# Six slots for streamed weight tiles, packed masks, and a head's high key halves copied on the chip instead of loaded twice

## The chip, the cores and the metric

One Trainium2 chip; the kernel runs on 8 of its cores, which execute the same program side by side, each on its own share of the token rows, without exchanging data. The metric is the device time in microseconds of the slowest core. TensorE does the matmuls, VectorE (DVE), ScalarE (ACT) and GpSimd (POOL) the elementwise work; SyncE (SP) and GpSimd issue the DMA transfers, which 16 DMA engines of each core carry out. A core works out of its on-chip memory (SBUF, 128 partitions) and accumulates matmuls in PSUM banks.

## The reference

One layer of a streaming encoder, for a prompt of 2048 tokens and a running stream of 32 new tokens behind 2048 cached ones; width 1024, 8 heads of 64.

```python
h = layer_norm(x)
proj = h @ w_in
x_a, gate_b, gate_c, z_a, q, k, v, f_logit, z_b, merge = split(proj)
u = gate_c * x_a
y_a = gate_b * causal_conv3(u) * silu(z_a)
logf = log_sigmoid(f_logit + b_f); c = cumsum(logf)
logits = (q @ k.T) * 64 ** -0.5 + c[query] - c[key]     # only keys at or before the query
y_b = softmax(logits) @ v * silu(z_b)
g_a, g_b = sigmoid(merge) halves
mixed = g_a * (y_a @ w_proj_a) + g_b * (y_b @ w_proj_b)
y = layer_norm(2 ** 0.25 * x + mixed @ w_out)
```

## The kernel before

Everything is float32. To keep its precision each matmul operand is split into a high half, of the type fp32r, and the rest, the low half; a product is then three matmuls, high by high, low by high and high by low (L634, L635 and L636 in the profile).

Each core first projects all tokens to keys and values, in 8 chunks of two token tiles (until about 233 us), and writes both halves of both to DRAM. Then come 72 weight tiles of 128 columns: `KINDS[m]` for m = 0 to 55, eight of the two mixers' projections and eight of the output projection. Tiles 0 to 31 (`N_PRE` = 32) come before attention: four for the queries, sixteen for the convolution's parts (xa, c, b, za), eight with cached keys of the sample (ck) and four for z_b. Then come 64 attention units `u`, 8 for each head `h`, with the gate tiles (g) and the cached values (cv) woven in, and at the end the output projections and the norm (from about 496 us).

A weight tile is 512 KB. SyncE loads it (`load_w`, L481) into a slot, `raw`; ScalarE splits off the high half (`split_w`, L996, into `w_hi`), VectorE the low half (`low_w`, L1257, into `w_lo`), both two tiles ahead of TensorE. The halves have 3 places (`RING`). The slots are `RAWS` = 5 while tiles 6 to about 30 are loaded, three of their own and two in the room of the values; a slot's next load is issued once VectorE has split what stood in it (`w_lo`). `RAW_OF` says which slot a tile has, and SyncE's loop over m = 2 to 33 issues the load that follows in the slot of tile m, and then whatever the table `beside` names at that m: masks, keys, values. All queues are in order: what stands behind a waiting instruction waits too. At step m VectorE and ScalarE split tile m + 2, then do the extra work of step m, then take what TensorE has made of tile m. The first maxima of the logits, head 0 and 1, are among this extra work (`sb_piece_max`, L1404 and L1407; TensorE's part is L813).

The keys of a head are needed in two forms. `km[h % 3]` (`sb_k_main`) has 64 rows of high halves and rows with the cumulated forget values and ones, set by GpSimd (L1766). `ks[h % 2]` (`sb_k_cross`) has the high halves in rows 0 to 63 and the low halves in rows 64 to 127, so that one matmul over 128 rows gives both cross terms. `load_km` and `load_ks` bring them from DRAM, `load_v` the values (`vv`). SyncE waits in `load_ks(h)` and `load_v(h)` for the readers of head h - 2 (`qk_done`, `pv_done`). In attention `load_km(h + 2)` and `load_ks(h + 1)` come at the first unit of head h, `load_v(h + 1)` at its third. TensorE makes the logits, VectorE the low half of the probabilities (`sb_probs_lo`, L1510). GpSimd's queue has the query moves (`move_q`, L1669 to L1671), the memset L1766, and then by head the rows of maxima (`load_q_rows`) and the spreading of the sums (`spread_sums`).

The two masks of the logits are loaded as float32 at step 5 and cast to bfloat16 by VectorE at step 9 (L1486 to L1488), together with an identity.

## Time and profile before

| | |
|---|---|
| runs, us | 581.33, 574.16, 574.25; median 574.25 |
| profiled execution, us | 575.67; span of its slowest core 573.9 |
| spans of cores 0 to 7, us | 573.9, 563.3, 567.0, 572.8, 567.0, 563.8, 570.3, 562.6 |
| busy on core 0 | TensorE 88%, VectorE 61%, ScalarE 39%, GpSimd 19% |
| moved by DMA on core 0 | 97.16 MB, mean 169 GB/s |

The span runs from the first to the last instruction of a core; the time of an execution is a little longer. The profile shows the slowest core, 0, unless another is named. A wait is idle time of an engine just before an instruction, with what ended it. The granted clock is a share of TensorE's full 2.4 GHz.

### The profile page before, as it was taken

What the parts mean: (1) busy time and instruction counts of PE and PEld (TensorE: products, weight loads), DVE (VectorE), ACT (ScalarE), POOL (GpSimd) and SP (SyncE); (2) the same over time, 40 slices, a digit from 0 to 9 for tenths busy, and PEclk for the clock granted to TensorE, in tenths of its full rate; (3) what the DMA queues carried; (4) which work ended last, traced back from release to release, by engine and by line L of the source; (5) the groups of instructions that cost most, each with busy time, mean ns of one, the idle gap of its engine ahead of it and who ended that gap; (6) DMA issues with size and microseconds to landing.
All of it is one profiled execution on the core that took longest, in us unless ns stands there. A gap on an engine that the chain in (4) does not pass through costs nothing.

```text
span 573.9 us, 10186 instructions; the slowest of 8 cores (562.6 to 573.9 us)
## 1 busy us (share of the span) xinstructions
PE 506.6 (88%) x4012; PEld 482.6 (84%) x4012; DVE 349.4 (61%) x685; ACT 222.6 (39%) x441; POOL 106.7 (19%) x184
## 2 busy tenths in 40 slices
PE   6699999999999899998957879998999996779960
PEld 2699999999999899997956878997999885679960
DVE  4776646665556731577655847563766765579663
ACT  4342213223223231444533366444554564735300
POOL 0422322223222300476000000001111110100004
PEclk9799999999999999999997889998999999879995
DMA  7719596986948439899998582579787996425301
GB/s 227 255 37 166 151 145 165 170 136 124 173 113 117 71 66 182 202 302 236 222 274 254 99 256 75 131 210 254 172 247 208 257 218 247 161 74 184 111 1 75
DMA packets 54900, 97.16 MB, mean 169 GB/s; under 512 B 11330, under 2 KB 37242, under 8 KB 53316
## 3 DMA queue, kind: packets, MB, share of 16 engines
q1 hardware_dynamic: 52516, 93.71, 68.0%
q0 software_dynamic: 2336, 2.80, 2.4%
q8 instruction: 32, 0.52, 0.4%
q14 instruction: 16, 0.13, 0.1%
HBM read 74.91 MB, written 19.72 MB: 165 GB/s over the span
## 4 chain that ended last, share of the span: by engine, by line
PE 65%; DMA 12%; DVE 11%; ACT 6%; issue 2%; POOL 1%; SPq 1%; POOLq 1%; ACTq 0%; DVEq 0%
PE bank L634 18%; PE bank L635 17%; PE bank L636 17%; DMA sb_w_raw<-w_tiles 6%; DMA sb_k_main<-d_forget_prompt 4%; PE bank L647 3%; PE bank L813 2%; PE bank L866 2%; DMA d_values_lo<-sb_v_stage_lo 2%; ACT sb_w_hi L996 2%; DVE sb_w_lo L1257 2%; PE bank L867 2%; DVE sb_x L1239 2%; PE bank L686 1%; DVE sb_x L1233 1%
## 5 line engine op out<-in xcount | busy, mean ns | idle before, releaser
L1257 DVE TENSOR_TENSOR sb_w_lo<-sb_w_raw,sb_w_hi 128x1024 fp32r<-128x1024 f32 x72 | 88.1, 1225 | 51.0 <-ACT sb_w_hi L996 50.7
L996 ACT ACTIVATE sb_w_hi<-sb_w_raw 128x1024 fp32r<-128x1024 f32 x72 | 76.1, 1058 | 57.2 <-PE bank L636 34.2
L634 PE MATMUL bank<-sb_own_h_hi,sb_w_hi 128*128 128x260 f32 (+1 forms) x320 | 95.9, 300 | 1.5 <-DVE sb_w_lo L1257 1.5
L635 PE MATMUL bank<-sb_own_h_lo,sb_w_hi 128*128 128x260 f32 (+1 forms) x320 | 94.3, 295 | 0.0
L636 PE MATMUL bank<-sb_own_h_hi,sb_w_lo 128*128 128x260 f32 (+1 forms) x320 | 94.1, 294 | 0.0
L634 PE MATMUL bank<-sb_wv_hi,sb_h_hi 128*128 128x256 f32 (+3 forms) x272 | 80.0, 294 | 1.4 <-DVE sb_h_lo L1264 1.4
L636 PE MATMUL bank<-sb_wv_hi,sb_h_lo 128*128 128x256 f32 (+3 forms) x272 | 78.2, 287 | 0.0
L635 PE MATMUL bank<-sb_wv_lo,sb_h_hi 128*128 128x256 f32 (+3 forms) x272 | 77.9, 287 | 0.0
L634 PE MATMUL bank<-sb_h_hi,sb_wk_hi 128*128 128x256 f32 (+1 forms) x256 | 72.4, 283 | 1.1 <-DVE sb_k_stage_lo L1276 1.1
L635 PE MATMUL bank<-sb_h_lo,sb_wk_hi 128*128 128x256 f32 (+1 forms) x256 | 73.0, 285 | 0.0
L636 PE MATMUL bank<-sb_h_hi,sb_wk_lo 128*128 128x256 f32 (+1 forms) x256 | 72.6, 284 | 0.0
L635 PEld LDWEIGHTS bank<-sb_own_h_lo,sb_w_hi 128*128 128x128 f32 x320 | 63.2, 197 | 1.9
L634 PEld LDWEIGHTS bank<-sb_own_h_hi,sb_w_hi 128*128 128x128 f32 x320 | 63.2, 198 | 1.9 <-DVE sb_w_lo L1257 1.8
L636 PEld LDWEIGHTS bank<-sb_own_h_hi,sb_w_lo 128*128 128x128 f32 x320 | 63.0, 197 | 0.0
L634 PEld LDWEIGHTS bank<-sb_wv_hi,sb_h_hi 128*128 128x128 f32 (+1 forms) x272 | 51.6, 190 | 2.0 <-DVE sb_h_lo L1264 1.8
L635 PEld LDWEIGHTS bank<-sb_wv_lo,sb_h_hi 128*128 128x128 f32 (+1 forms) x272 | 51.5, 189 | 0.2
L636 PEld LDWEIGHTS bank<-sb_wv_hi,sb_h_lo 128*128 128x128 f32 (+1 forms) x272 | 51.3, 189 | 0.2
L634 PEld LDWEIGHTS bank<-sb_h_hi,sb_wk_hi 128*128 128x128 f32 x256 | 48.6, 190 | 1.2 <-issue 1.2
L635 PEld LDWEIGHTS bank<-sb_h_lo,sb_wk_hi 128*128 128x128 f32 x256 | 48.5, 189 | 0.0
L636 PEld LDWEIGHTS bank<-sb_h_hi,sb_wk_lo 128*128 128x128 f32 x256 | 48.1, 188 | 0.0
L1152 ACT ACTIVATE sb_probs_hi<-bank 128x512 fp32r<-128x512 f32 (+3 forms) x64 | 26.2, 409 | 55.4 <-PE bank L869 55.2
L1028 ACT ACTIVATE sb_v_own<-bank 32x256 f32<-32x256 f32 x34 | 12.8, 377 | 89.8 <-PE bank L636 49.4
(244 smaller groups left out, 1145.1 us busy)
## 6 DMA issues: line engine op xcount, KB each, us to landing
sb_w_raw<-w_tiles SPq DMA_DIRECT2D x75, 512.0 KB, 7.6
sb_x<-x SPq DMA_DIRECT2D x16, 512.0 KB, 6.9
d_values_hi<-sb_v_stage_hi SPq DMA_DIRECT2D x8, 528.0 KB, 8.2
d_values_lo<-sb_v_stage_lo SPq DMA_DIRECT2D x8, 528.0 KB, 11.6
sb_values_hi<-d_values_hi SPq DMA_DIRECT2D x8, 528.0 KB, 9.6
sb_values_lo<-d_values_lo SPq DMA_DIRECT2D x8, 528.0 KB, 10.9
sb_k_main<-d_keys_hi SPq DMA_DIRECT2D x8, 512.0 KB
sb_k_cross<-d_keys_hi SPq DMA_DIRECT2D x8, 512.0 KB, 8.5
```

What stands on the lines that cost most here:

```text
L634: pe.matmul(out, w[0], x[0], start=first, stop=False)
L635: pe.matmul(out, w[0], x[1], start=False, stop=False)
L636: return pe.matmul(out, w[1], x[0], start=False, stop=last)
L647: last = pe.transpose(turn_bank[half][:, k * P:k * P + r], x_sb[t % 3][0:r, (4 * half + k) * P:(4 * half + k + 1) * P], eye[0:r, 0:r])
L813: pe.matmul(max_bank[:, 0:SB], qm[0:HD + 2, h, a * P:(a + 1) * P], km[h % 3][0:HD + 2, c * SB:(c + 1) * SB], start=True, stop=True).then_i ...
L866: pe.matmul(to, km[h % 3][:, cols], qm[:, h, :], start=(b == 0), stop=False, skip_group_check=True)
L867: pe.matmul(to, ks[h % 2][:, cols], qs[:, h, :], start=False, stop=False, skip_group_check=True)
L996: act.activation(to, of[:, :, :], ACT.Copy).then_inc(w_hi, 1)
L1028: act.activation(vown[t % 2][o, half * ATT // 2:(half + 1) * ATT // 2], of[o], ACT.Copy)
L1152: act.activation(high, logit, ACT.Exp).then_inc(p_hi, 1)
L1239: dve.scalar_tensor_tensor(out=xt[r], in0=xt[r], scalar=rstd[r, b:b + 1], in1=shift[r, :], op0=ALU.mult, op1=ALU.add).then_inc(h_done, 1)
L1257: dve.tensor_tensor(lo, raw_of(n)[0][:, :, :], hi.bitcast(F32), ALU.subtract).then_inc(w_lo, 1)
```

## The change

- **Slots.** `RAWS` goes from 5 to 6. The three extra slots lie in the room of the gates instead of the values', and are used through tile 37; the fourth gate's eviction (`j == 3`) therefore waits until tile 37 is split. Tiles 5, 6 and 7 are loaded in the last key/value chunk, between its stores. From step 2 on SyncE then loads tile m + 6, where it was m + 5.
- **Masks.** The host packs both masks and the identity as bfloat16 in one array of 128 x 608 words, loaded with the late constants in chunk 4. The two loads at step 5, the three casts at step 9 and the waits for them go.
- **Keys.** `load_ks` brings the low halves only. GpSimd copies rows 0 to 63 from `km` to `ks` (`copy_k`, 64 x 2048), after `km` has arrived and, from head 2 on, after the logits of head h - 2; TensorE waits for it at a head's first logits (`k_copied`).
- **Places of other loads.** Key rows of head 0 from step 11 to 10, of head 1 from 14 to 16, of head 2 from 22 to 28; key halves of head 0 from 16 to 20, of head 1 from 25 to unit 0; values of head 0 from 18 to 23, of head 1 from 29 to unit 2; the sample's new values from 30 to unit 8.

```diff
-RAWS = RING + 2
-RAW_OF = [m % RING for m in range(2 * RING)]
-RAW_OF += [(m + RING) % RAWS for m in range(N_W) if 2 * RING + m <= 28]
-RAW_OF += [(m + 2) % RING for m in range(len(RAW_OF), N_W)]
+RAWS = 2 * RING
+LAST_SIX = N_PRE + 5
+RAW_OF = [0, 1, 2, 0, 1, 3, 4, 5]
+RAW_OF += [(2, 0, 1, 3, 4, 5)[(m - len(RAW_OF)) % RAWS] for m in range(len(RAW_OF), LAST_SIX + 1)]
+RAW_OF += [(2, 0, 1)[(m - len(RAW_OF)) % RING] for m in range(len(RAW_OF), N_W)]
...
-    raw += [sb(f"w_raw{RING + i}", [P, KT, P], v_at + 4 * NB * HV * x) for i, x in enumerate((1, 3))]
+    raw += [sb(f"w_raw{RING + i}", [P, KT, P], gates_at + 4 * KT * P * (1 + i)) for i in range(RING)]
...
+                (masks_b[:, :].bitcast(F32), masks),
...
+                if c == CHUNKS - 1 and (what, i) in (("k", 1), ("k", 2), ("v", NB)):
+                    sp.wait_ge(turned, 2 * TILES)
+                    load_w(W_KV + 5 + (("k", 1), ("k", 2), ("v", NB)).index((what, i)))
...
         def load_ks(h):
             if h >= 2:
                 sp.wait_ge(qk_done, NG * (h - 1))
-            for i in range(2):
-                sp.dma_start(ks[h % 2][HD * i:HD * i + HD, :].bitcast(F32), kd[i][h * HD:(h + 1) * HD, 0:SEQ])\
-                  .then_inc(ks_in[h % 2], 16)
+            sp.dma_start(ks[h % 2][HD:P, :].bitcast(F32), kd[1][h * HD:(h + 1) * HD, 0:SEQ]).then_inc(ks_in[h % 2], 16)
...
-        beside = {4: lambda: load_new_keys(), 5: lambda: load_masks(), 11: lambda: load_km(0), 14: lambda: load_km(1),
-                  16: lambda: load_ks(0), 18: lambda: load_v(0), 22: lambda: load_km(2), 25: lambda: load_ks(1),
-                  27: lambda: store_conv(), 29: lambda: load_v(1), 30: lambda: load_new_values()}
+        beside = {4: lambda: load_new_keys(), 10: lambda: load_km(0), 16: lambda: load_km(1), 20: lambda: load_ks(0),
+                  23: lambda: load_v(0), 27: lambda: store_conv(), 28: lambda: load_km(2)}
...
-                load_w(W_KV + 2 * RING)
-                load_w(W_KV + 2 * RING + 1)
...
-            if g == 2 and 1 <= h < H - 1:
+            if u == 0:
+                load_ks(1)
+            if g == 2 and h < H - 1:
                 load_v(h + 1)
+            if u == NG:
+                load_new_values()
...
             if g == 0:
-                pe.wait_ge(ks_in[h % 2], 32 * (h // 2 + 1))
+                pe.wait_ge(ks_in[h % 2], 16 * (h // 2 + 1))
+                pe.wait_ge(k_copied, h + 1)
...
+                if j == 3:
+                    act.wait_ge(w_lo, W_DVE + LAST_SIX + 1)
...
-            if m == 9:
-                dve.wait_ge(mask_in, 32)
-                dve.tensor_copy(eye_b[:, :], eye[:, :])
-                dve.tensor_copy(kmask_b[:, :, :], kmask32[:, :, :])
-                dve.tensor_copy(qmask_b[:, :], qmask32[:, :]).then_inc(consts_done, 1)
...
+        def copy_k(h):
+            pool.wait_ge(km_in[h % 3], 32 * (h // 3 + 1))
+            if h >= 2:
+                pool.wait_ge(qk_done, NG * (h - 1))
+            pool.tensor_copy(ks[h % 2][0:HD, :], km[h % 3][0:HD, :].bitcast(F32)).then_inc(k_copied, 1)
...
+        copy_k(0)
         load_q_rows(0)
+        copy_k(1)
         load_q_rows(1)
         for h in range(H):
             if h + 2 < H:
+                copy_k(h + 2)
                 load_q_rows(h + 2)
             spread_sums(h)
```

SyncE's queue in the middle of the 32 tiles, from the key rows of head 1 to the values of head 0, before (a row is a line, a transfer to<-from with its shape, and the semaphores that it waits for; `sb_k_main1` is `km[1]`, `sb_k_cross0` is `ks[0]`, `sb_w_raw2` slot 2):

```order
L567 DMA sb_k_main1_153<-d_keys_hi 64x2048 [waits km_ones]
L568 DMA sb_k_main1_153<-d_forget_prompt 2x16x128
L481 DMA sb_w_raw2_57<-w_tiles 128x1024 [waits w_lo]
L481 DMA sb_w_raw3_161<-w_tiles 128x1024 [waits w_lo]
L576 DMA sb_k_cross0_155<-d_keys_hi 64x2048
L576 DMA sb_k_cross0_155<-d_keys_lo 64x2048
L481 DMA sb_w_raw4_162<-w_tiles 128x1024 [waits w_lo]
L481 DMA sb_w_raw0_55<-w_tiles 128x1024 [waits w_lo]
L583 DMA sb_values_hi0_157<-d_values_hi 128x1056
L583 DMA sb_values_lo0_159<-d_values_lo 128x1056
```

and from the same place after:

```order
L565 DMA sb_k_main1_151<-d_keys_hi 64x2048 [waits km_ones]
L566 DMA sb_k_main1_151<-d_forget_prompt 2x16x128
L480 DMA sb_w_raw3_159<-w_tiles 128x1024 [waits w_lo]
L480 DMA sb_w_raw4_160<-w_tiles 128x1024 [waits w_lo]
L480 DMA sb_w_raw5_161<-w_tiles 128x1024 [waits w_lo]
L480 DMA sb_w_raw2_55<-w_tiles 128x1024 [waits w_lo]
L573 DMA sb_k_cross0_153<-d_keys_lo 64x2048
L480 DMA sb_w_raw0_53<-w_tiles 128x1024 [waits w_lo]
L480 DMA sb_w_raw1_54<-w_tiles 128x1024 [waits w_lo]
L480 DMA sb_w_raw3_159<-w_tiles 128x1024 [waits w_lo]
L579 DMA sb_values_hi0_155<-d_values_hi 128x1056
L579 DMA sb_values_lo0_157<-d_values_lo 128x1056
```

Two weight tiles stood between the key rows of head 1 and the key halves of head 0, and four stand there now; the key halves are one transfer where there were two, and three tiles follow ahead of the values, where there were two.

VectorE at step 9, between the low half of tile 11 and the convolution's operations, before:

```order
L1257 TENSOR_TENSOR sb_w_lo_63<-sb_w_raw_161,sb_w_hi_60 128x1024 [waits w_hi]
L1486 CAST sb_eye_b<-sb_eye 128x128 [waits mask_in]
L1487 CAST sb_key_mask_b<-sb_key_mask_171 128x64
L1488 CAST sb_query_mask_b<-sb_query_mask_170 128x1024
L1443 TENSOR_TENSOR sb_u_halo<-bank,sb_x_a 128x34 [waits u_step,xa_done,tile_done]
L1444 TENSOR_TENSOR sb_u<-bank,sb_x_a 128x4
L1445 TENSOR_TENSOR sb_u<-bank,sb_x_a 128x16x16
L1448 TENSOR_TENSOR sb_u_halo<-sb_u_halo,sb_halo_keep 128x34 [waits u_step]
```

and after:

```order
L1254 TENSOR_TENSOR sb_w_lo_61<-sb_w_raw_159,sb_w_hi_58 128x1024 [waits w_hi]
L1440 TENSOR_TENSOR sb_u_halo<-bank,sb_x_a 128x34 [waits u_step,xa_done,tile_done]
L1441 TENSOR_TENSOR sb_u<-bank,sb_x_a 128x4
L1442 TENSOR_TENSOR sb_u<-bank,sb_x_a 128x16x16
L1445 TENSOR_TENSOR sb_u_halo<-sb_u_halo,sb_halo_keep 128x34 [waits u_step]
L1447 TENSOR_TENSOR sb_u<-sb_u_halo,sb_halo_state 128x16x2 [waits u_step]
L1448 TENSOR_TENSOR sb_u<-sb_u_halo,sb_halo_state 128x2
```

The three casts of the identity and the masks, and with them the wait for their loads, no longer stand between the tile and the convolution.

GpSimd's queue behind the memset of the forget rows, before (`sb_neg_rows` are the maxima for a head's extra query rows, `d_sums` the sums of its probabilities):

```order
L1696 DMA sb_q_main<-sb_neg_rows_79 1x2x128 [waits neg_read]
L1696 DMA sb_q_main<-sb_neg_rows_79 1x2x128
L1696 DMA sb_q_main<-sb_neg_rows_80 1x2x128 [waits neg_read]
L1696 DMA sb_q_main<-sb_neg_rows_80 1x2x128
L1696 DMA sb_q_main<-sb_neg_rows_79 1x2x128 [waits neg_read]
L1696 DMA sb_q_main<-sb_neg_rows_79 1x2x128
L1703 DMA d_sums<-sb_o_head_138 16x1x16 [waits o_copied]
L1711 DMA sb_sum_rows_140<-d_sums 64x256 [waits sums_out0]
```

and after:

```order
L1695 CAST sb_k_cross_153<-sb_k_main_150 64x2048 [waits km_in0]
L1688 DMA sb_q_main<-sb_neg_rows_77 1x2x128 [waits neg_read]
L1688 DMA sb_q_main<-sb_neg_rows_77 1x2x128
L1695 CAST sb_k_cross_154<-sb_k_main_151 64x2048 [waits km_in1]
L1688 DMA sb_q_main<-sb_neg_rows_78 1x2x128 [waits neg_read]
L1688 DMA sb_q_main<-sb_neg_rows_78 1x2x128
L1695 CAST sb_k_cross_153<-sb_k_main_152 64x2048 [waits qk_done,km_in2]
L1688 DMA sb_q_main<-sb_neg_rows_77 1x2x128 [waits neg_read]
L1688 DMA sb_q_main<-sb_neg_rows_77 1x2x128
L1701 DMA d_sums<-sb_o_head_136 16x1x16 [waits o_copied]
L1709 DMA sb_sum_rows_138<-d_sums 64x256 [waits sums_out0]
```

Ahead of each pair of query rows a copy of 64 x 2048 now stands, which waits for the key rows of its head (`km_in`) and from head 2 on for earlier logits (`qk_done`).

## Rows read from the trace of the kernel before

**Rows 1.** Cores: span and mean granted clock of TensorE.

```profile
core 0: 573.9 us, clock 0.948
...
core 3: 572.8 us, clock 0.939
```

**Rows 2.** Waits of TensorE, core 0, 233 to 350 us (in total, times, longest).

```profile
PE bank L813 <- DVE sb_piece_max L1407: 11.4, 4, 6.5
PE bank L740 <- DVE sb_w_lo L1257: 2.6, 1, 2.6
PE bank L813 <- DVE sb_piece_max L1404: 1.8, 1, 1.8
PE bank L634 <- DVE sb_w_lo L1257: 1.5, 1, 1.5
```

**Rows 3.** The same view of core 3.

```profile
PE bank L813 <- DVE sb_piece_max L1407: 10.5, 4, 5.6
...
PE bank L740 <- DVE sb_w_lo L1257: 1.7, 1, 1.7
...
PE bank L634 <- DVE sb_w_lo L1257: 0.7, 1, 0.7
```

**Rows 4.** ScalarE's timeline, core 0: start, length, what; in brackets idle time before.

```profile
298.60 1.06 ACT L996 ACTIVATE sb_w_hi<-sb_w_raw 128x1024 fp32r<-128x1024 f32 x1 [4.80 <-DMA sb_w_raw<-w_tiles]
...
303.85 1.06 ACT L996 ACTIVATE sb_w_hi<-sb_w_raw 128x1024 fp32r<-128x1024 f32 x1 [1.67 <-DMA sb_w_raw<-w_tiles]
```

**Rows 5.** Windows of core 0: busy by engine, then clock, DMA share, GB/s.

```profile
262.00:277.00 15.00, 12.45 (x87) 11.55 (x86) 12.96 (x21) 5.79 (x7) 5.25 (x3) 0.89 1.04 235
...
303.40:309.10 5.70, 5.65 (x23) 5.56 (x24) 2.67 (x4) 1.06 (x1) 0.00 (x0) 0.52 1.03 276
```

**Rows 6.** SyncE's timeline, core 0: weight loads at the start of the 32 tiles.

```profile
236.46 6.11 SPq L481 DMA_DIRECT2D sb_w_raw<-w_tiles  x5
```

**Rows 7.** DMA issues of core 0: count, KB each, median us to landing.

```profile
sb_w_raw<-w_tiles SPq DMA_DIRECT2D x75, 512.0 KB, 7.6
...
sb_values_hi<-d_values_hi SPq DMA_DIRECT2D x8, 528.0 KB, 9.6
...
sb_k_cross<-d_keys_hi SPq DMA_DIRECT2D x8, 512.0 KB, 8.5
...
sb_q_main<-sb_q_hi POOLq DMA_DIRECT2D x8, 64.0 KB, 6.6
```

**Rows 8.** VectorE's timeline, core 0, 262 to 274 us.

```profile
263.10 1.23 DVE L1257 TENSOR_TENSOR sb_w_lo<-sb_w_raw,sb_w_hi 128x1024 fp32r<-128x1024 f32 x1 [1.74 <-ACT sb_w_hi L996]
...
265.54 2.38 DVE L1488 CAST sb_query_mask_b<-sb_query_mask 128x1024 bf16<-128x1024 f32 x1
```

**Rows 9.** GpSimd's timeline, core 0: memset of the forget rows, three in one row.

```profile
261.84 5.53 POOL L1766 MEMSET sb_k_main<- 4x2048 f32 x3
```

**Rows 10.** Waits of TensorE, core 0, 460 to 492 us.

```profile
PE bank L634 <- DVE sb_probs_lo L1510: 4.8, 2, 3.7
```

**Rows 11.** ScalarE's timeline, core 0, 460 to 492 us.

```profile
480.71 1.06 ACT L996 ACTIVATE sb_w_hi<-sb_w_raw 128x1024 fp32r<-128x1024 f32 x1 [2.70 <-DMA sb_w_raw<-w_tiles]
```

**Rows 12.** GpSimd's lines by shape: busy us, mean ns, idle before.

```profile
L1658 POOL CAST sb_own_h_lo<-sb_h_lo 128x128 fp32r<-128x128 f32 x16 | 5.6, 353 | 0.0
...
L1659 POOL CAST sb_own_h_lo<-sb_h_lo 128x16 fp32r<-128x16 f32 x17 | 3.3, 196 | 0.0
```

**Rows 13.** Timeline of core 0, 9 to 24 us, GpSimd and VectorE.

```profile
11.04 1.28 DVE L1239 SCALAR_TENSOR_TENSOR sb_x<-sb_x,sb_small,sb_shift 128x1024 f32<-128x1024 f32 x1 [0.86 <-ACT sb_shift L1040]
...
19.91 2.34 POOL L1716 TENSOR_TENSOR sb_wv_lo<-sb_w_first,sb_wv_hi 128x1024 fp32r<-128x1024 f32 x1
...
20.04 3.29 DVE L1239 SCALAR_TENSOR_TENSOR sb_x<-sb_x,sb_small,sb_shift 128x1024 f32<-128x1024 f32 x1 [0.52 <-POOL sb_small L1649]
```

**Rows 14.** Timeline of core 0, 412 to 415 us, VectorE and TensorE.

```profile
412.23 0.56 DVE L1510 TENSOR_TENSOR sb_probs_lo<-sb_probs,sb_probs_hi 128x448 fp32r<-128x448 f32 x1
...
414.75 0.26 PE L634 MATMUL bank<-sb_probs_hi,sb_values_hi 128*66 128x224 f32 x1
```

More of the change, by code:

```diff
@@ L157, in build @@
 def build(nc, x, ln_in, w_tiles, w_f, b_f, conv_w, cache_logf, ln_out, keep, phantom, halo_keep,
-          halo_state, ident, sum_to, sum_before, query_mask, key_mask, new_mask, block_rows, head_cols, fold,
+          halo_state, ident, sum_to, sum_before, masks, new_mask, block_rows, head_cols, fold,
           y_prompt, y_sample, k_own, v_prompt, v_sample, logf_prompt, logf_sample, conv_prompt, conv_sample):
@@ L199, in build @@
     eye = keep_sb("eye", [P, P])
-    eye_b = keep_sb("eye_b", [P, P], BF16)
-    qmask_b = keep_sb("query_mask_b", [P, KT * P], BF16)
-    kmask_b = keep_sb("key_mask_b", [P, 2, 2 * RUN], BF16)
+    masks_b = keep_sb("masks_b", [P, KT * P + P + 4 * RUN], BF16)
+    qmask_b, eye_b = masks_b[:, 0:KT * P], masks_b[:, KT * P:KT * P + P]
+    kmask_b = masks_b[:, KT * P + P:].rearrange("p (b r) -> p b r", b=2)
     raw = [keep_sb(f"w_raw{i}", [P, KT, P]) for i in range(RING)]
@@ L378, in build @@
     first_in = w_in[0:RING] + [sem(f"first_in{i}") for i in range(RING, W_KV)]
-    rows_in, rows_spread, rows_done, eye_in, const_in, late_const_in, mask_in = (
-        sem(s) for s in ("rows_in", "rows_spread", "rows_done", "eye_in", "const_in", "late_const_in", "mask_in"))
-    pool_set, set_up, consts_done, brows_done = (
-        sem(s) for s in ("pool_set", "set_up", "consts_done", "brows_done"))
+    rows_in, rows_spread, rows_done, eye_in, const_in, late_const_in = (
+        sem(s) for s in ("rows_in", "rows_spread", "rows_done", "eye_in", "const_in", "late_const_in"))
+    pool_set, set_up, brows_done = (sem(s) for s in ("pool_set", "set_up", "brows_done"))
     stats_done, aggr_done, var_done, rstd_done, gained, h_done = (
@@ L406, in build @@
         sem(s) for s in ("max_done", "max_read", "max_step", "neg_turned", "neg_read"))
+    k_copied = sem("k_copied")
     q_rows = [sem(f"q_rows{i}") for i in range(2)]
@@ L621, in _ @@
             for m in SPLIT_AT[u]:
-                load_w(W_KV + RAW_NEXT[m])
+                if m in RAW_NEXT:
+                    load_w(W_KV + RAW_NEXT[m])
         for m in range(N_IN + 2, N_W - RING):
@@ L719, in sum_f @@
         def sum_f():
-            pe.wait_ge(late_const_in, 176)
+            pe.wait_ge(late_const_in, 192)
             pe.wait_ge(logf_done, 3)
@@ L806, in max_piece @@
                 pe.wait_ge(qm_ones, 1)
-                pe.wait_ge(consts_done, 1)
                 pe.wait_ge(f_lo, 3)
@@ L1063, in _ @@
                     high_h(i)
-        act.wait_ge(late_const_in, 176)
+        act.wait_ge(late_const_in, 192)
         act.activation(brows[:, :], brows32[:, :], ACT.Copy).then_inc(brows_done, 1)
@@ L1329, in logf @@
             dve.wait_ge(logf_done, 1)
-            dve.wait_ge(late_const_in, 176)
+            dve.wait_ge(late_const_in, 192)
             for rows, cols, x in ((slice(0, P), slice(0, H), 0), (slice(0, DEC), slice(NB * H, TILES * H), 1)):
@@ L1804, in tile, with paired @@
         return m[:, at:at + P].reshape(-1, P, P).transpose(1, 0, 2)
+    def paired(m):
+        return (m.astype(f32).view(np.uint32) >> 16).astype(np.uint16).view(f32)
     xa, b, c, za, q, k, v, f, zb, g = (0, 512, 1024, 1536, 2048, 2560, 3072, 3584, 3592, 4104)
@@ L1838 @@
         sum_before=np.concatenate([np.kron(np.triu(np.ones((NB, NB), f32), 1), np.eye(H, dtype=f32)),
-                                   np.tile(np.eye(H, dtype=f32), (NB, 1))], axis=1), query_mask=query_mask.astype(f32), key_mask=key_mask.astype(f32),
+                                   np.tile(np.eye(H, dtype=f32), (NB, 1))], axis=1),
+        masks=paired(np.concatenate([query_mask, np.eye(P), key_mask.reshape(P, 4 * RUN)], axis=1)),
         new_mask=new_mask.astype(f32), block_rows=np.tile(np.pad(np.repeat(np.eye(H, dtype=f32), SOWN, axis=1), ((0, 0), (0, SROWS))), (2, 1)),
```

8 lines of the change are left out of this document (removed).

## The prediction

> **What bounds the kernel now.** I read the cores first: core 0 is the slowest at 573.9 us and core 3 follows at 572.8 [rows 1], so a gain counts only as far as both have it. The page's busy shares then say that TensorE is the engine to follow (88% of the span), so the second view is its waits in the stage in which the change moves most, the 32 tiles before attention (233 to 350 us). There core 0 waits 11.4 us, in four pieces and 6.5 at the longest, for the first maxima of the logits (L1407), 2.6 for the low half of a weight tile ahead of a cached-key tile (L740) and 1.5 for one ahead of a projection tile (L634) [rows 2]; core 3 has the same three waits at 10.5 (longest 5.6), 1.7 and 0.7 [rows 3]. The reader is to see that VectorE is named, but is not the cause: it works through its queue in order, and behind ScalarE. The third view, ScalarE's rows, shows who is late: its split of a tile stands 4.80 us at 298.60 and 1.67 us at 303.85 for the DMA that brings the tile [rows 4]. The fourth, the windows, shows why the tile is late, with the DMA engines full (share 1.04 and 1.03), and what it costs besides the waits: a granted clock of 0.89 in 262 to 277, and of 0.52 in 303.4 to 309.1, right behind the longest wait, where TensorE works at about the lower of its two levels, 1.2 GHz, although it is busy for 5.65 of 5.70 us [rows 5].
>
> **The six slots and the bytes taken out of the way.** I count what the DMA engines must bring between the first of the late tiles being issued (236.46, tile 5, [rows 6]) and tile 24 being split (303.85, [rows 4]). Before: 20 tiles of 512 KB (10.49 MB), the sample's new keys (0.13), the masks (0.56), two key heads with their forget rows (1.08), the pair of key halves of head 0 (1.05), its values (1.08) and 24 query moves of 64 KB (1.57), by the sizes in [rows 7] and the shapes in the code: 15.96 MB in 67.4 us, 237 GB/s. After: tiles 5 to 7 are on the chip before, so 17 tiles (8.91); masks, key halves and values go elsewhere or behind tile 24; with new keys, two key heads and the moves it is 11.69 MB. At 237 GB/s that is 49.3 us, so tile 24 is there at about 286. TensorE would want it at about 303.85 less what it has lost up to there, 2.6 + 1.4 + 1.5 + 4.7 by the list below, that is at 294. So the tiles come in time with 8 us to spare, and what the late tiles cost goes:
> - the 1.5 us wait of L634, all of it: 1.5;
> - of the longest wait, 6.5, the part beyond the 1.8 that the same place shows at a later piece, where no tile is late (L1404 in [rows 2]): 4.7;
> - the low clock behind it: 5.65 x (1 - 0.52) = 2.7 [rows 5];
> - the wait of 2.6 at L740 and the clock around it, 12.45 x (1 - 0.89) = 1.4. This one comes from two causes, the late tile and the three casts of the masks, of which the last takes 2.38 us at 265.54 [rows 8] right in front of the convolution's operations. The casts are gone. But GpSimd's memset of the forget rows runs until 261.84 + 5.53 = 267.37 [rows 9], and the cast, 2.38 us, ends only after it; the convolution may meet it now. I give half of the wait back, 1.3, and take 1.4 + 1.3 = 2.7.
>
> The sum is 1.5 + 4.7 + 2.7 + 2.7 = 11.6 on core 0. On core 3 the three waits are 0.9 shorter each or nearly so (5.6 for 6.5, 1.7 for 2.6, 0.7 for 1.5), 2.6 in all, so with the same remainder and the same clock its gain is 9.0. The bounds are 2.7 (only the casts' place is mended) and 12.9 (the 1.3 goes too).
>
> Edits that I cost at nothing: the packed mask load is 311 KB in chunk 4, where TensorE and not the DMA engines is the full one; tiles 5 to 7 are loaded behind stores of the last chunk, under the same cover; the wait of the third gate's eviction is for a split that the order puts three units ahead. SyncE's queue: at step 10 it now waits for the memset (267.37) with the loads of tiles 17 and on behind it. Tiles 11 to 16 are then in flight or landed. 23 matmuls took 5.65 us at a clock of 0.52 [rows 5], so a tile takes some 2.9 us at full clock, and six cover 17 us, more than any time by which SyncE can be early. If this cover were gone, the price would be the old one, and that is the second rival. The later places of the other loads (values of head 0 at step 23, key halves of head 1 at unit 0, its values at unit 2) have their first readers after the 32 tiles, or a whole head later.
>
> **The keys loaded once.** In attention 512 KB less are brought per head. What this can be worth stands in 460 to 492: TensorE waits 4.8 us in two pieces for the low half of the probabilities (L1510), because VectorE and ScalarE are behind a tile that landed late, 2.70 us at 480.71 [rows 10, 11]. A head brings 0.54 MB of key rows, 1.05 of key halves and 1.08 of values, 2.67 MB, and a fifth of that goes; the last head's share the DMA engines with two more constants of 512 KB. The bounds are 0 and 4.8; I take 2.0, less than half, since the values and the constants stay in front of the tile.
>
> **The copies.** GpSimd gets eight of them, 64 rows by 2048, and no row of before has this. GpSimd's casts of 128 and of 16 columns take 353 and 196 ns [rows 12]: 157 ns for 112 columns, 1.4 ns each, which gives 196 + 2032 x 1.4 = 3.0 us. From below there is the memset, 5.53 / 3 = 1.84 us for 2048 columns [rows 9]; from above the two-input subtraction, 2.34 us for 1024 [rows 13], 4.7 for 2048. I take 3.0, since a copy is most like the casts. TensorE waits for the copy only if it is late for a head's first logits, and it is issued a head ahead: nothing. The price lies on VectorE. While GpSimd ran the subtraction from 19.91 for 2.34 us, VectorE's operation at 20.04 took 3.29 us, where the same one took 1.28 at 11.04 [rows 13]; it was held for just about GpSimd's length. Beside the memset, which reads nothing, the tile's low half took its usual 1.23 at 263.10 [rows 8, 9]. So a copy, which reads, may hold a two-input operation of VectorE for up to 3.0 us.
>
> The Trainium skill ("SBUF — State Buffer", section "SBUF: two separate sides") says that VectorE and GpSimd share one pair of ports by an exclusive lock for the length of an instruction, which a VectorE operation with two SBUF inputs takes against a GpSimd operation that reads SBUF, and that the loser blocks fully; this speaks against the change. The 3.29 against 1.28 and the undisturbed 1.23 agree with it. With the rule the copies cost what follows; were it not to hold for a one-input copy, that term would be nothing and the forecast 3.5 lower.
>
> What of it reaches TensorE depends on VectorE's lead. In attention the low half of 412.23 + 0.56 was ready at 412.79 and TensorE came to it at 414.75 [rows 14]: a lead of 2.0. A copy of 3.0 costs at most 1.0 there, and VectorE must be at such an operation just then; six copies, at most 6.0, and I take 0.5. The copies of heads 0 and 1 fall among the 32 tiles, where VectorE is busy 12.96 of 15 us [rows 5] with just the splits that TensorE waits for. I take half a copy for each, 1.5 + 1.5. The copies cost 3.5; the bounds are 0 and, with every copy 1.0 past its lead or fully on the path in the first stage, 2 x 3.0 + 6 x 1.0 = 12.
>
> **The sum.** Core 0: 573.9 - 11.6 - 2.0 + 3.5 = 563.8. Core 3: 572.8 - 9.0 - 2.0 + 3.5 = 565.3, now the slowest. The profiled execution took 575.67, 1.8 more than its span, and the median of the runs is 574.25, 1.4 below it. So the time is 565.3 + 1.8 - 1.4 = 565.7, that is 1.5% less; a change within 2% is about what a measurement of this kernel cannot tell from none.
>
> **Rivals.**
> *The copies are hidden, and all the waits go.* For: VectorE is idle for a third of the time over the span, and GpSimd almost all of attention. Core 0: 573.9 - 12.9 - 4.8 = 556.2; core 3: 572.8 - 10.3 - 4.8 = 557.7; time 558. Against: every term of the list would have to come whole.
> *The tiles still come late.* The DMA engines stay full until 305, since the loads only move forward, and the saved queue is filled with key heads ahead of the tiles (heads 0 and 1 at steps 10 and 16); or SyncE's wait for the memset uses up the sixth slot. Then only the casts' 2.7 and attention's 2.0 come: 573.9 - 2.7 - 2.0 + 3.5 = 572.7, time 573. For it: shares of 1.03 and 1.04 over the stage. Against: 4.3 MB less by tile 24, a quarter.
> *Slower: the copy is long.* GpSimd and VectorE hold each other, and the copy takes T on VectorE's path with a lead of 2.0. All eight then cost 8 x (T - 2.0). At the bound of 4.7 us that is 22: core 3 at 572.8 - 11.0 + 22 = 583.8, time 584. It makes the kernel slower than before from 8 x (T - 2.0) = 11.0 on, T = 3.4, if all eight are on the path. For it: nothing on VectorE and GpSimd shows that they overlap when both read. Against: a lead is lost only where a copy falls on such an operation.
>
> **How the numbers follow.** I give the forecast 0.50 (with its bounds some 560 to 570), the hidden copies 0.22, the late tiles 0.18, the long copy 0.10. The range must leave out no more than 0.2: the long copy (0.10) and the outer ends of the two others, so 556 to 574. Faster by over 2% is below 562.8: nearly all of the first rival (0.20) and a quarter of the forecast (0.13), 0.33. Slower by over 2% is above 585.7: half of the long copy, 0.05. The rest is 0.62.
>
> **What would show it.** Right: ScalarE's splits between 265 and 305 wait for no DMA; the wait at the first maxima is 1.8 and not 6.5, and the clock behind it near 1; GpSimd's copies are near 3.0 us, and one or two splits of VectorE beside them take 3 to 4 us where 1.23 is usual. Wrong: waits of ScalarE for tiles as long as before (the second rival); copies over 3.4 us with waits of TensorE for VectorE in each head (the third); copies beside which VectorE keeps its usual times (the first). Most open is the length of the copy, which no row has.

## The result, and the profile after

The changed kernel takes 568.02 us in the median of 4 runs (564.82 to 569.75), against 577.79 for the kernel before in the same series; the ratio is 0.9878 with a 95% interval of 0.9831 to 0.9926. It is faster by 1.2%, by less than 2%. This ratio and those below leave out runs in which one half of the cores took longer at a lower granted clock, so it lies nearer to 1 than the quotient of the medians, 0.983; the profiles of the masks alone and of the copies made twice are of such runs. The forecast was 565.7 us and a fall of 1.5%, its range 556 to 574. The profiled execution took 566.93 us where that of before took 575.67.

The cores first, as in [rows 1]. Cores 0 and 3 are 12.9 and 11.5 us shorter, but the slowest is now core 4, which was at 567.0 us before (the table of times):

```profile
core 0: 561.0 us, clock 0.956
...
core 3: 561.3 us, clock 0.955
core 4: 565.0 us, clock 0.945
```
TensorE's waits of core 0 in the 32 tiles, the answer to [rows 2] (maxima L1404 and L1401 here for L1407 and L1404 there):

```profile
PE bank L807 <- DVE sb_piece_max L1404: 7.0, 4, 2.5
PE bank L807 <- DVE sb_piece_max L1401: 1.8, 1, 1.8
PE bank L718 <- DVE sb_logf L1329: 0.8, 1, 0.8
```
The waits for weight tiles (L740, L634 there) are gone, and the longest at the first maxima is 2.5 us where it was 6.5. What remains, 7.0 us in four pieces, is much the same on every core (the longest piece 2.2 to 2.7). Windows of core 0, as in [rows 5]; the second holds the longest wait that is left, the third belongs to the output projections:

```profile
262.00:277.00 15.00, 15.00 (x114) 13.76 (x113) 13.19 (x22) 8.31 (x11) 4.16 (x2) 1.00 1.03 293
286.00:296.00 10.00, 7.85 (x47) 7.14 (x46) 6.73 (x11) 3.35 (x6) 0.00 (x0) 0.84 1.02 254
...
500.00:520.00 20.00, 20.00 (x168) 20.00 (x167) 17.17 (x32) 9.06 (x13) 0.00 (x0) 1.00 0.56 189
```
TensorE is busy all the time from 262 to 277 and at a clock of 1.00, where it was busy 12.45 us of 15 at 0.89. The DMA engines are as full as before (share 1.03 for 1.04), but carry 293 GB/s where they carried 235. Behind the longest wait the clock still falls (0.84 in 286 to 296, and 0.50 in the last 2 us of it). ScalarE, which [rows 4] showed waiting, waits for a tile once on four of the cores and never on the other four; on core 4 it is

```profile
276.88 1.06 ACT L991 ACTIVATE sb_w_hi<-sb_w_raw 128x1024 fp32r<-128x1024 f32 x1 [1.27 <-DMA sb_w_raw<-w_tiles]
```
The copies, which had no row before, all eight on core 0, and then one of core 4 with VectorE's operations beside it and later:

```profile
L1695 POOL CAST sb_k_cross<-sb_k_main 64x2048 fp32r<-64x2048 f32 x8 | 16.4, 2046 | 43.0 <-PE bank L864 33.3 <-DMA sb_k_main<-d_forget_prompt 9.7
```
```profile
275.88 2.42 POOL L1695 CAST sb_k_cross<-sb_k_main 64x2048 fp32r<-64x2048 f32 x1 [8.83 <-DMA sb_k_main<-d_forget_prompt]
276.47 2.12 DVE L1472 TENSOR_TENSOR sb_ya_lo<-sb_ya,sb_ya_hi 128x260 fp32r<-128x260 f32 x1
...
292.96 0.42 DVE L1472 TENSOR_TENSOR sb_ya_lo<-sb_ya,sb_ya_hi 128x260 fp32r<-128x260 f32 x1
```
A copy takes 2.05 us in the mean of eight. The one at 275.88 and VectorE's low half of a convolution tile at 276.47 met: 2.12 us, where the same operation took 0.42 at 292.96. In attention each of the six copies meets one operation of VectorE, on every core, and always the low half of 64 columns of probabilities; again core 4:

```profile
353.02 2.25 POOL L1695 CAST sb_k_cross<-sb_k_main 64x2048 fp32r<-64x2048 f32 x1 [8.51 <-PE bank L864]
354.05 1.30 DVE L1502 TENSOR_TENSOR sb_probs_lo<-sb_probs,sb_probs_hi 128x64 fp32r<-128x64 f32 x1
```
Such an operation takes 1.14 to 1.44 us beside a copy and 0.22 without one. Over the eight heads, of which six have a copy there, it goes from 0.22 us in the mean to 0.99 (core 4, before and after):

```profile
L1510 DVE TENSOR_TENSOR sb_probs_lo<-sb_probs,sb_probs_hi 128x64 fp32r<-128x64 f32 x8 | 1.8, 220 | 0.0
```
```profile
L1502 DVE TENSOR_TENSOR sb_probs_lo<-sb_probs,sb_probs_hi 128x64 fp32r<-128x64 f32 x8 | 7.9, 988 | 0.0
```
TensorE waits at none of these places: its waits for probabilities come at 464 us or later on every core, and the last copy ends at 455 at the latest.

In attention the waits of core 0 are

```profile
PE bank L807 <- DMA sb_k_main<-d_forget_prompt: 6.1, 3, 3.0
PE bank L629 <- DVE sb_probs_lo L1502: 1.2, 3, 0.6
```
so those for the probabilities went from 5.2 us (4.8 of them in [rows 10]) to 1.2, and those for the key rows from 3.8 to 6.1.

The stages, as means over the 8 cores: the one before attention from the store of the core's own keys to the first probability (113.5 us before, 103.5 after), attention to the last probability (139.1 and 139.3), the rest (82.7 and 82.6). By these means the whole gain lies in the 32 tiles. In them TensorE's waits fell from 17.0 to 10.4 us a core and what the clock cost (busy time by one minus the granted clock, over tenths of the stage) from 6.4 to 3.9: 9.1 of the 10.0 us.

Why core 4 is the slowest: its stage before attention is 102.2 us, the shortest of all, but it comes to it at 235.5 us (232.8 before) and its last stage takes 87.6 us against 81.4 on core 0, because the granted clock there is 0.81 and 1.00 on core 0 (last row of the windows above):

```profile
500.00:520.00 20.00, 20.00 (x152) 20.00 (x152) 16.11 (x30) 8.90 (x12) 0.00 (x0) 0.81 0.52 160
```
Core 5 has the same clock there, and its last stage takes 86.0. Before, the same befell cores 2 and 3, at 85.4 us each. The change touches nothing there; which cores have it differs from one profile to the next, and with it by how much the slowest core gains.

### The profile page after: what moved, and what is told of

Read it like the earlier page. It is cut to its first block, busy times and chain, and to the rows that moved or that the text cites. A ratio compares the mean times of both kernels' runs of the same rounds, so it can differ in the third digit from the quotient of the medians.

```text
span 565.0 us, 10198 instructions; the slowest of 8 cores (552.3 to 565.0 us)
## 1 busy us (share of the span) xinstructions
PE 507.3 (90%) x4012; PEld 483.9 (86%) x4012; DVE 353.3 (63%) x682; ACT 222.7 (39%) x441; POOL 123.0 (22%) x192
## 4 chain that ended last, share of the span: by engine, by line
PE 73%; DVE 10%; DMA 7%; ACT 4%; issue 2%; POOL 1%; POOLq 1%; SPq 0%; ACTq 0%; DVEq 0%
PE bank L629 20%; PE bank L630 19%; PE bank L631 19%; PE bank L642 3%; PE bank L807 3%; DMA sb_k_main<-d_forget_prompt 2%; PE bank L861 2%; DMA d_values_lo<-sb_v_stage_lo 2%; PE bank L862 2%; DVE sb_x L1236 2%; DMA sb_w_raw<-w_tiles 1%; DVE sb_w_lo L1254 1%; PE bank L681 1%; ACT sb_w_hi L991 1%; DVE sb_x L1230 1%
## 5 line engine op out<-in xcount | busy, mean ns | idle before, releaser
L629 PE MATMUL bank<-sb_own_h_hi,sb_w_hi 128*128 128x260 f32 (+1 forms) x320 | 94.5, 295 | 0.0
L630 PE MATMUL bank<-sb_own_h_lo,sb_w_hi 128*128 128x260 f32 (+1 forms) x320 | 93.0, 291 | 0.0
L631 PE MATMUL bank<-sb_own_h_hi,sb_w_lo 128*128 128x260 f32 (+1 forms) x320 | 92.9, 290 | 0.0
L630 PEld LDWEIGHTS bank<-sb_own_h_lo,sb_w_hi 128*128 128x128 f32 x320 | 61.8, 193 | 1.9
L629 PEld LDWEIGHTS bank<-sb_own_h_hi,sb_w_hi 128*128 128x128 f32 x320 | 62.0, 194 | 0.3 <-DVE sb_w_lo L1254 0.2
L631 PEld LDWEIGHTS bank<-sb_own_h_hi,sb_w_lo 128*128 128x128 f32 x320 | 61.8, 193 | 0.0
L1023 ACT ACTIVATE sb_v_own<-bank 32x256 f32<-32x256 f32 x34 | 12.8, 376 | 85.9 <-PE bank L631 43.4
```

What stands on the lines that cost most here:

```text
L629: pe.matmul(out, w[0], x[0], start=first, stop=False)
L630: pe.matmul(out, w[0], x[1], start=False, stop=False)
L631: return pe.matmul(out, w[1], x[0], start=False, stop=last)
L1023: act.activation(vown[t % 2][o, half * ATT // 2:(half + 1) * ATT // 2], of[o], ACT.Copy)
```

## The experiments

Each time is a ratio to the kernel before, with its 95% interval; the stage lengths and waits are means over the 8 cores of one profile each. "Tile waits" is the time that ScalarE waited for weight tiles from 256 to 332 us.

| kernel | ratio | stage before attention | tile waits | attention | waits in it: key rows, probabilities |
|---|---|---|---|---|---|
| before | 1 | 113.5 | 15.3 | 139.1 | 2.9, 2.9 |
| slots alone | 0.9979 (0.9950 to 1.0008) | 111.9 | 10.8 | 141.2 | 4.0, 2.8 |
| masks alone | 0.9960 (0.9925 to 0.9996) | 113.3 | 15.8 | 141.7 | 4.0, 3.1 |
| copies alone | 0.9958 (0.9922 to 0.9994) | 110.1 | 12.8 | 139.2 | 3.5, 2.0 |
| places alone | 0.9912 (0.9865 to 0.9959) | 109.0 | 5.8 | 141.1 | 3.8, 2.8 |
| slots and places | 0.9835 (0.9782 to 0.9889) | 106.6 | 4.3 | 140.1 | 3.8, 2.5 |
| changed, without slots | 0.9852 (0.9789 to 0.9916) | 107.5 | 5.2 | 139.9 | 4.0, 1.8 |
| changed, without copies | 0.9815 (0.9751 to 0.9879) | 104.3 | 0.9 | 141.4 | 3.8, 3.0 |
| changed | 0.9878 (0.9831 to 0.9926) | 103.5 | 0.7 | 139.3 | 4.0, 1.5 |
| changed, copied twice | 0.9901 (0.9856 to 0.9945) | 105.9 | 3.0 | 140.4 | 3.2, 2.3 |
| changed, keys sooner | 0.9766 (0.9720 to 0.9812) | 105.1 | 3.1 | 133.8 | 0, 2.0 |
| before, keys sooner | 0.9855 (0.9804 to 0.9905) | 114.5 | 14.6 | 136.1 | 0.2, 3.1 |
| no copies, keys sooner | 0.9719 (0.9688 to 0.9749) | 105.2 | 2.1 | 135.4 | 0.1, 2.8 |
| keys sooner, constants later | 0.9691 (0.9615 to 0.9768) | 103.3 | 0.3 | 132.7 | 0.1, 1.2 |

How much a profile scatters can be read from kernels whose stage is the same: 103.5, 105.1 and 103.3 us with tile waits of 0.7, 3.1 and 0.3; 113.5 and 114.5 for the two with the stage of before. Attention scatters more: before, slots alone and masks alone have the same order there and take 139.1, 141.2 and 141.7. A difference below some 2 us in the stage, or 2.6 in attention, between single profiles says nothing.

**The four parts, each alone.** The slots alone are the change of `RAW_OF`, the slots' place, the three early loads and the wait at the fourth gate:

```diff
-RAWS = RING + 2
+RAWS = 2 * RING
...
+                if c == CHUNKS - 1 and (what, i) in (("k", 1), ("k", 2), ("v", NB)):
+                    sp.wait_ge(turned, 2 * TILES)
+                    load_w(W_KV + 5 + (("k", 1), ("k", 2), ("v", NB)).index((what, i)))
```

> The kernel before with the six slots alone (masks, key halves and the places of all other loads as before). Theory, tiles in time: the stage before attention gains because weight tiles stop being late; the three tiles loaded in the last chunk are 1.5 MB of the 4.3 MB by which the queue ahead of tile 24 gets shorter, 6 us at 237 GB/s, so the wait of 6.5 us at the first maxima falls to 2 to 4, and the kernel is 4 to 8 us faster than before. Rival, bytes: with the DMA engines full a slot more brings nothing by itself; within 2 us of before, and ScalarE still waits 3 us or more for a tile around 290 to 305. Rival, casts: within 3 us of before.

The time did not move beyond the measurement, as the rival on bytes had it. The loads of core 0 in 233 to 310 us show why, before and with the slots alone:

```profile
sb_w_raw<-w_tiles SPq DMA_DIRECT2D x25, 512.0 KB, 10.7
```
```profile
sb_w_raw<-w_tiles SPq DMA_DIRECT2D x25, 512.0 KB, 13.7
```
A tile is asked for one tile sooner and takes 13.7 us to land instead of 10.7: the slot lengthens the queue. ScalarE still waits on most cores (in all 0.2 us on core 2, 19.3 on core 6), and 4.67 us at the longest on core 0:

```profile
294.20 1.06 ACT L999 ACTIVATE sb_w_hi<-sb_w_raw 128x1024 fp32r<-128x1024 f32 x1 [4.67 <-DMA sb_w_raw<-w_tiles]
```
The masks alone:

```diff
+                (masks_b[:, :].bitcast(F32), masks),
...
-            if m == 9:
-                dve.wait_ge(mask_in, 32)
-                dve.tensor_copy(eye_b[:, :], eye[:, :])
...
```

> The kernel before with the packed masks alone. Theory, tiles in time: 0.56 MB less in the stage are 2.4 us of transfer, and the three casts are gone; the wait of 2.6 us at the cached-key tile falls to about 1, the longest wait by some 2; 2 to 4 us faster than before. Rival, casts: the casts are the main thing; 6 us or more faster. Rival, bytes: 2 to 3 us.

2.3 us at the middle of the interval, as the theory and the rival on bytes had it; the casts are not the main thing. Of the theory's two waits one went: at the cached-key tile TensorE waits at most 0.5 us on any core, where it waited 1.6 to 2.7. The other did not: the longest at the first maxima is 4.4 to 7.7, before 3.0 to 6.5. The tile waits stayed, and the stage's profile shows no gain, so where the 2.3 lie is not settled by it.

The copies alone:

```diff
-            for i in range(2):
-                sp.dma_start(ks[h % 2][HD * i:HD * i + HD, :].bitcast(F32), kd[i][h * HD:(h + 1) * HD, 0:SEQ])\
-                  .then_inc(ks_in[h % 2], 16)
+            sp.dma_start(ks[h % 2][HD:P, :].bitcast(F32), kd[1][h * HD:(h + 1) * HD, 0:SEQ]).then_inc(ks_in[h % 2], 16)
```

> The kernel before with the high key halves copied by GpSimd instead of loaded, all other loads in their old places. Theory, tiles in time: 0.52 MB less ahead of the late tiles, so 1 to 3 us from the stage before attention, and attention itself within 1 us of before on the mean of the cores. Rival, copies hidden in attention: the copies cost VectorE 2 to 4 us in attention, so the whole kernel is within 1 us of before or slower.

2.4 us faster, attention the same on the mean, with 0.9 us less of waits for the probabilities: the theory, as far as the scatter lets one say so. Cores differ widely here: ScalarE of core 0 waits for no tile, those of cores 4, 6 and 7 for more than 20 us; one core would have told the wrong story.

The places alone:

```diff
-        beside = {4: lambda: load_new_keys(), 5: lambda: load_masks(), 11: lambda: load_km(0), 14: lambda: load_km(1),
-                  16: lambda: load_ks(0), 18: lambda: load_v(0), 22: lambda: load_km(2), 25: lambda: load_ks(1),
...
+        beside = {4: lambda: load_new_keys(), 5: lambda: load_masks(), 10: lambda: load_km(0), 16: lambda: load_km(1), 20: lambda: load_ks(0),
+                  23: lambda: load_v(0), 27: lambda: store_conv(), 28: lambda: load_km(2)}
...
```

> The kernel before with nothing but the new places of the loads (key halves and values of heads 0 and 1 later, masks still loaded and cast, both key halves loaded, five slots). Theory A: most of the gain of the stage, since 2.1 MB no longer stand ahead of tile 24; the longest wait at the first maxima falls from 6.5 to 2.7, the stage to 105 to 109 us on the mean, the kernel 3 to 7 us faster than before. Rival B: the stage stays at 111 us or more, since every load only moves its lateness to a later tile.

5 us faster and the longest wait at the maxima at 2.3, as theory A had it; the stage ends at the edge of its bounds, and the wait at the cached-key tile, where the casts still stand, grew to 4.0 on core 0 (2.1 to 4.0 on the eight cores, 1.6 to 2.7 before):

```profile
PE bank L816 <- DVE sb_piece_max L1410: 7.0, 4, 2.3
PE bank L743 <- DVE sb_w_lo L1260: 4.0, 1, 4.0
```
**Two and three parts.** The changed kernel with five slots:

```diff
-RAWS = 2 * RING
+RAWS = RING + 2
...
+                load_w(W_KV + 2 * RING)
+                load_w(W_KV + 2 * RING + 1)
```

> The changed kernel with the five slots of before: masks packed, keys copied, loads in their new places. The slots alone had moved nothing, the copies alone had ended the waits of ScalarE for tiles. Theory A, bytes and places make the gain: the stage before attention stays within 2 us of the changed kernel (mean of the cores 103 to 106 us), the kernel within 2 us of it. Rival B, the sixth slot is what lets the shorter queue help: the stage is 4 us or more longer than in the changed kernel (107 us or more), ScalarE waits for tiles again.

Between the two: the stage is 107.5 us, 4 longer (2.4 to 4.2 than the three profiles with the stage of the changed kernel), and tiles are waited for again (5.2 us), which is rival B; the time of the kernel is not above the changed one's beyond the intervals, which is theory A. The premise that the copies alone ended the tile waits was read on core 0 and fails on the others. The slots alone brought 1.6 us of stage, within the scatter, and bring 4.0 here. Slots and places together in the kernel before, with the masks cast and both halves loaded:

```diff
-RAWS = RING + 2
+RAWS = 2 * RING
...
-                  16: lambda: load_ks(0), 18: lambda: load_v(0), 22: lambda: load_km(2), 25: lambda: load_ks(1),
...
+                  23: lambda: load_v(0), 27: lambda: store_conv(), 28: lambda: load_km(2)}
...
```

> The kernel before with the six slots and the new places of the loads together; masks loaded and cast, both key halves loaded. Theory, after the runs so far: ScalarE's waits for tiles (15 us a core before, 11 with the slots alone, 6 with the places alone, 1 in the changed kernel) need these two and nothing else; they fall below 2 us a core, the stage before attention is 104 to 107 us on the mean, the kernel 1 to 2% faster than before. Rival, bytes: without the 0.56 MB of masks and 0.5 MB of key halves out of the way the waits stay at 4 us or more, the stage at 108 us or more. The casts are still there, so a wait of 1 to 3 us at the cached-key tile may stay in either case.

The stage is 106.6 us and the kernel 1.65% faster, as the theory had it; the tile waits of 4.3 us are the rival's, though none costs TensorE a long wait at the maxima. The wait left by the casts is there, 2.1 us on core 0:

```profile
PE bank L819 <- DVE sb_piece_max L1415: 7.1, 4, 2.2
PE bank L746 <- DVE sb_w_lo L1265: 2.1, 1, 2.1
```
So of the 10.0 us of the stage the places give about 4.5, the slots with them 2.4 more, and masks and copies the rest, with the scatter told above. The shares depend on the order: taken out of the changed kernel, the slots cost 4.0. The changed kernel without the masks or without the places alone was not run. The changed kernel without copies, both halves loaded at the new places:

```diff
-            sp.dma_start(ks[h % 2][HD:P, :].bitcast(F32), kd[1][h * HD:(h + 1) * HD, 0:SEQ]).then_inc(ks_in[h % 2], 16)
+            for i in range(2):
+                sp.dma_start(ks[h % 2][HD * i:HD * i + HD, :].bitcast(F32), kd[i][h * HD:(h + 1) * HD, 0:SEQ])\
...
-        copy_k(0)
```

> The changed kernel with both key halves loaded, as before, and no copies. Theory, tiles in time: the stage before attention stays within 1 us of the changed kernel, attention gets 1 to 4 us longer because a head brings 512 KB more; the kernel is 1 to 4 us slower than the changed one, 3 to 6 faster than before. Rival, copies hidden in attention: 2 to 3 us faster than the changed one, 9 or more faster than before.

The stage is 104.3 us, within 1 us, and the waits for the probabilities are 3.0 us again where the copies leave 1.5. The time speaks against the theory: by the middles of the intervals it is 3.6 us faster than the changed kernel, as the rival had it, not slower. But the intervals overlap, and the stages do not show what the rival says: attention is not shorter without copies, 141.4 against 139.3, a difference within the scatter. Which of the two holds is not shown.

**The price of a copy.** Each copy made twice:

```diff
+            pool.tensor_copy(ks[h % 2][0:HD, :], km[h % 3][0:HD, :].bitcast(F32)).then_inc(k_once, 1)
+            pool.wait_ge(k_once, h + 1)
             pool.tensor_copy(ks[h % 2][0:HD, :], km[h % 3][0:HD, :].bitcast(F32)).then_inc(k_copied, 1)
```

> The changed kernel with each of GpSimd's eight copies made twice, one after the other, and TensorE waiting for the second. Theory, copies lie beside the path: GpSimd has some 16 us more work, VectorE is held by up to 1.7 us at an operation or two, and the kernel stays within 1.5 us of the changed one. Rival, each copy costs its own length on VectorE's path: 8 x 2.05 us, of which half or more shows; 8 us or more slower than the changed one.

1.3 us slower than the changed kernel by the middle of the intervals, which overlap: not 8. But the second copy does show: TensorE waits for a tile's low half again, 1.9 us a core where it was 0.2, as here on core 0,

```profile
PE bank L629 <- DVE sb_w_lo L1254: 1.7, 1, 1.7
```
behind a convolution operation that the first copy holds and two splits, one of them beside the second copy, that take 4.04 us together where 1.23 each is usual. With 4.1 us in a row GpSimd outlasts VectorE's lead; with 2.05 it hardly does. In attention TensorE waits 0.6 us a core for a transposed maximum (`sb_neg_max`), which it does not with single copies; the 2.3 us for the probabilities come only when the last copy has long ended (on core 0 it ends at 456.5, and the first such wait at 473.3).

**The key rows in attention.** In the changed kernel the load of the key rows of head 4 goes out at 373.39 us, right behind a weight load, in SyncE's rows of core 0:

```profile
366.08 7.27 SPq L480 DMA_DIRECT2D sb_w_raw<-w_tiles  x2
373.39 0.45 SPq L565 DMA_DIRECT2D sb_k_main<-d_keys_hi  x1
```
GpSimd's copy for head 3 had waited for the very same logits and started at 369.87:

```profile
369.87 1.90 POOL L1695 CAST sb_k_cross<-sb_k_main 64x2048 fp32r<-64x2048 f32 x1 [4.82 <-PE bank L864]
```
so SyncE could have asked 3.5 us sooner. It stood at the weight load's wait, and TensorE then waits for those rows:

```profile
381.23 0.63 PE L807 MATMUL bank<-sb_k_main,sb_q_main 66*128 66x512 f32 x1 [2.70 <-DMA sb_k_main<-d_forget_prompt]
```
With the loads put ahead of that weight load:

```diff
-            if g == 0 and h:
+            if g == NG - 1:
+                if h + 3 < H:
+                    load_km(h + 3)
                 if h + 2 < H:
-                    load_km(h + 2)
-                if h + 1 < H:
-                    load_ks(h + 1)
+                    load_ks(h + 2)
```

> The changed kernel with the key rows of head h + 3 and the key halves of head h + 2 asked for one unit sooner in SyncE's queue, ahead of the weight load that stood in front of them; their waits for the earlier logits stay. Theory: of the waits for key rows in attention, 6.1 us on core 0, the two long ones (2.7 and 3.0) come from SyncE standing 3.5 us at that weight load's wait after the logits were done; both go, and attention gets 3 to 5 us shorter on core 0, the kernel 2 to 5 us faster than the changed one. Rival: the transfer itself is the limit, or the weight load is then late in its turn; within 1 us of the changed one.

The waits for key rows are gone on every core and attention is 5.5 us shorter on the mean; the ratio falls from 0.9878 to 0.9766, some 6.5 us, a little more than expected. Attention of core 0, all that is left to 485 us:

```profile
PE bank L629 <- DVE sb_probs_lo L1502: 2.3, 3, 1.7
PE bank L928 <- DVE sb_o_sample L1548: 0.3, 1, 0.3
```
The same edit in the kernel before:

> The kernel before with the key rows of head h + 3 and the key halves of head h + 2 asked for one unit sooner, and nothing else. Theory: the wait for key rows is SyncE's order and not a result of the change, so it goes here too: 2.9 us of waits on the mean of the cores and the clock behind them, attention 3 to 5 us shorter, the kernel 3 to 5 us faster than before. Rival, the full DMA engines: with 512 KB more per head the rows come no sooner; within 1.5 us of before, with waits for key rows of 2 us or more left.

1.45% faster, as much as the whole change under study: the waits for key rows fall from 2.9 to 0.2 us, so they were SyncE's order all along. The gain of some 8.4 us is more than the 3 to 5 expected, and attention is only 3.0 us shorter in the profile, or 4.6 against the mean of before, slots alone and masks alone; what the slowest core gained besides is not explained. Without copies, the edits of the two kernels above together:

> The changed kernel without copies (both key halves loaded) and with the keys asked for one unit sooner. What the copies are worth with the key rows' wait out of the way. Theory, the copies are nearly free and the 512 KB they save are worth the waits for the low half of the probabilities, 3.0 us with both loads against 1.5 with copies: 1 to 3 us slower than the changed kernel with the keys sooner, so some 12 us faster than before. Rival, the copies cost what they save: the same time within 1 us, or faster.

0.9719 against 0.9766, 2.7 us faster by the middles, with intervals that overlap: again not slower, the rival. In the profiles the waits for the probabilities are 2.8 against 2.0 and attention is 1.6 us longer, both within the scatter of profiles, and the slowest cores, 560.5 and 561.7 us, are as in the times. Whether the copies are worth anything to the slowest core stays open; by the middles of the intervals the waits that they take away do not show in the time, in either pair of runs. Last, the output's two constants one head later:

```diff
-            if u == NG * 6:
-                sp.wait_ge(qk_done, NG * 6)
+            if u == NG * 7:
+                sp.wait_ge(qk_done, NG * 7)
                 for i, to in enumerate((out_gain, out_shift)):
```

> The changed kernel with the keys sooner and, besides, the output's two constants of 512 KB loaded one head later, behind the last values. Theory: the wait for the low half of the probabilities that is left (2.0 us on the mean) stands behind a weight tile that shares the DMA engines with these constants; it falls below 1 us, the kernel is 1 to 2 us faster than with the keys sooner alone. Rival: the constants are then late for the output, or the tile is late behind the values anyway; the same time or slower.

The waits for the probabilities fall to 1.2 us (three short pieces, as on core 4), not below 1, and the ratio to 0.9691, 559.24 us in the median; the intervals of this kernel and of the one with the keys sooner alone overlap. By the middle of its interval it is the fastest of all here, 3.1% below the kernel before.

```profile
PE bank L627 <- DVE sb_probs_lo L1500: 1.2, 3, 0.6
```
## Why the prediction was right, and where it was not

**Late tiles.** Right: the waits for tiles are gone but for one of 1.3 us on four cores, and the longest wait fell to 2.5 (1.8 was given as the rest). The clock behind it was to be near 1 and is not (0.50 in 294 to 296): over the stage of core 0 it cost 7.8 us before and 4.4 after, 3.4 less where the terms took off 2.7 + 1.4, and the waits fell by 8.5 where they took off 7.5. The first stage's terms were 11.6 on core 0 and 9.0 on core 3, less 3.0 for the copies; it got 11.9 and 9.3 shorter (115.7 to 103.8, 113.1 to 103.8). The 1.3 us given back for the memset was not needed: TensorE is busy throughout 262 to 277.

**The byte account.** Its result held, its rate did not. I divided by 237 GB/s as if every byte cost the same. In the kernel before the engines were full in both of these windows, at 150 GB/s just after the key halves of head 0, transfers of 64 rows, were asked for (280.4), and at 406 once they had landed (the second at 297.5) and weight tiles and values, of 128 rows each, were under way:

```profile
282.00:284.00 2.00, 2.00 (x16) 1.88 (x16) 0.76 (x2) 1.86 (x3) 0.00 (x0) 1.00 0.96 150
...
300.00:302.00 2.00, 0.00 (x0) 0.00 (x0) 2.00 (x3) 1.68 (x3) 0.00 (x0) 0.50 1.03 406
```
So the key halves among the 2.1 MB moved out of the way were probably worth more than by the account, and the 1.5 MB of weight tiles loaded earlier less. That would be why the places carry the largest part of the gain and the slots alone none that is shown; it is argued from these windows, and no run tells the rows of a transfer from its place in the queue. The prediction had added the parts' bytes without saying which part was needed. Of the first rival the hidden copies came, and attention's gain is not seen; the third did not come. The second, late tiles, is what the slots alone showed.

**The copies, 3.5 us: over-sized.** They were taken at 3.0 us and are 2.05, or 1.9 undisturbed. The estimate from GpSimd's casts of 128 and 16 columns overshot, and the memset's 1.84 was the nearer end. The hold is as read from [rows 13]: VectorE's operation ends just behind the copy, 0.3 and 0.1 us in the two rows of core 4. By the rule of the Trainium skill ("SBUF — State Buffer", "SBUF: two separate sides") the port pair is locked for the whole instruction and the loser blocks; 2.12 us for 0.42 and 1.30 for 0.22 beside a copy agree. In attention the meeting that was held to be rare came with each of the six copies, and no wait of TensorE followed: a hold is 0.9 to 1.2 us, less than the lead of 2.0 that was read from [rows 14]. In the first stage the hold reached TensorE with 0.2 us a core at most. The step that failed is the share of half a copy on the path there: with tiles in time VectorE's lead is whole again, and only a second copy eats it up (1.9 us).

**Attention, 2.0 us: not seen in the total.** The waits for the probabilities did fall, from 2.9 to 1.5 a core; with copies and the old order they are 1.5 to 2.3, without copies 2.5 to 3.1. But attention is as long as before (139.3 for 139.1): the waits for the key rows stand at 4.0 for 2.9. Kernels whose attention is in the old order show 4.0 as well (slots alone, masks alone), so it is not shown that the change lengthened them; and as those two take 141.2 and 141.7, it is not shown either that attention gained nothing. The waits for key rows were 3.8 us on core 0 before, more than the term, and the prediction left them out.

**The slowest core.** The sum let cores 0 and 3 end at 563.8 and 565.3; they ended at 561.0 and 561.3. The time was near the forecast because core 4, with the low clock of its last stage, ended at 565.0. So two sums were too cautious by 3 to 4 us, and a core that the prediction did not follow gave that back. That the number came so near is to this extent luck; the mechanism of the late tiles is not.

## What to carry to other kernels

One more buffer in front of a full DMA queue brought nothing by itself here (0.9979) and 4.0 us of the stage once the order was mended: look at what stands ahead of the late transfer and whether it is needed yet, and then give the buffer. Follow an in-order issue queue at the places where a wait sits ahead of something that could already go; here a reordering by one unit was worth as much as the whole change. And compare all cores before believing one.
